# Attention scores kept in reversed query order, so that the relative-position bias is loaded without a flip

## The chip, the cores and the metric

One core of a Trainium2 chip runs the whole program. The time is the device time of one launch in microseconds; the kernel before was run three times. The engines are TensorE (PE, its weight loads PEld), VectorE (DVE), ScalarE (ACT), GpSimd (POOL) and the DMA queues, mostly fed by SyncE (SP).

## What is computed

One layer of a decoder trunk over 256 tokens of width 2048. The projection has 18512 columns; three branches (a spatial gate, a short convolution, sparse attention) are gated, projected, merged and projected back. The change touches the attention branch alone:

```python
rel = jax.nn.relu(jnp.einsum('bqhd,bsd->bqsh', iqb, ik))
score = jnp.einsum('bqsh,bqh->bqs', rel, iwb)
score = jnp.where(causal, score, NEG_INF)
_, idx = lax.top_k(score, topk)                  # 64 keys per query
dist = qpos[None, :, None] - idx
bias = rel_bias[t5_bucket(dist)]                 # depends on t - s alone
logits = einsum(q, k_sel) * scale + bias         # 8 heads of 128
p = jax.nn.softmax(logits, axis=-1)
out = einsum(p, v_sel)
```

The kernel computes it densely: the keys outside the top 64 get -1e30 added through a mask. The bias of a head is a Toeplitz matrix (it depends on the distance), so it is built from a table of one row per head.

## The kernel before, in words

The order of every engine's work is written out by hand, with semaphores. The weights come in pieces of 256 rows by 512 columns (`raw`, a ring of 4). ScalarE casts each piece to fp32r (`wh`, L341), VectorE subtracts to get the rest (`wl`, L567), and TensorE makes a *product* of it (`product`, L886): for 2 token tiles and 2 row blocks, three matmuls each (high by high, high by low, low by high, L898 to L900), 12 in all. Eight products (g = 0 to 7) fill a section of 512 columns; then ScalarE moves token tile 0 out of PSUM and VectorE tile 1 (`move`). After product n both engines prepare piece n + 4 (`split_ahead`): ScalarE waits for the product's end (`sub_used`), VectorE for ScalarE's cast.

The sections run in phases. Phase 1 (L954) has 4 sections. Phase 2 (L964) has 8 and beside them the indexer: `iq_s` is transposed after product 1 (L971), the scores' matmuls come after product 3 (L977, L978), VectorE sums them into `score` with the head weights `iw` (L649). Then come the top-k steps on VectorE and the mask. Phase 5 (L989) has 8 sections, and beside each runs one attention head: after product 1 q and k are transposed (L996), after product 2 the logits (L1000, L1001), on VectorE at g = 3 bias and maximum (L690 to L697), on ScalarE at g = 4 the exponentials with their row sums (L457), on TensorE after product 4 three transposes of `prob` (L1006), on VectorE at g = 5 their copy to `prob_t` (L700) and the reciprocal of the row sums (L703), on TensorE after product 6 the product with V (L1011 to L1013), on VectorE at g = 7 the division by the row sum together with the gate (L709). What VectorE has at g stands in its program ahead of `split_ahead` of g, and so behind the subtraction of g - 1.

The bias: TensorE makes a table of 8 by 512 (L947) from `rel_bias` and a one-hot matrix; GpSimd stores it to DRAM (L303) and loads it back skewed (L305), row p starting at element p. That gives every tile's rows in reverse order of the queries. Between phases 1 and 2 TensorE turns them round by four matmuls with the reversed identity `flip_s` (L961), and ScalarE copies the result to `bias` (L412). `iw` is transposed at the start (L950) and copied by L402.

Of the kernel before, what the change touches and what calls it, by code (L numbers as in the profile page):

```python
# [34 lines left out]
MAX_DISTANCE = 128  # L35
TAPS = 3
EPS = 1e-6
NEG = -1e30
# [48 lines left out]
def trunk(nc, x, norm_g, w_in, a_ws, a_b, b_conv, p_a, p_b, p_c, w_o, rel_bias, final_g,  # L87
          identity, flip, buckets, out):
    table_dram = nc.dram_tensor("bias_table", (HEADS, N), F32).ap()
    rows = lambda w: w.rearrange("(k p) n -> p k n", p=P)  # L90
# [5 lines left out]
    with ExitStack() as ctx:  # L96
# [19 lines left out]
        ws_t = sb("ws_t", [P, KW, P])  # L116
        ident = sb("ident", [P, P])
        ik_t = sb("ik_t", [P, SEQ])
        iw = sb("iw", [P, T, IDX_HEADS])
# [39 lines left out]
        small = early[:, 0, 2048:2048 + P]  # L159
        onehot = early[0:BUCKETS, 0, 2560:2560 + N]  # L160
        rel = early[0:BUCKETS, 0, 3072:3072 + HEADS]
        table = early[0:HEADS, 0, 3584:3584 + N]
        flip_s = early[:, 0, 4096:4096 + P]
        iw_s = early[IDX_DIM:IKW, 0, 4608:4608 + SEQ]

        bias_rev = keep[:, 1, 8 * N:12 * N]
        bias = keep[:, 0, 8 * N:12 * N].rearrange("p (h s) -> p h s", h=HEADS)
# [44 lines left out]
        table_done, table_ready, table_stored = sem("table_done"), sem("table_ready"), sem("table_stored")  # L212
        bias_loaded, bias_done, bias_ready = sem("bias_loaded"), sem("bias_done"), sem("bias_ready")
        iq_ready, iqt_done, iqt_ready = sem("iq_ready"), sem("iqt_done"), sem("iqt_ready")
# [4 lines left out]
        soft_step, prob_ready, probt_done, probt_ready = sem("soft_step"), sem("prob_ready"), sem("probt_done"), sem("probt_ready")  # L219
        pv_done, yc_step = sem("pv_done"), sem("yc_step")  # L220
        cg_ready, cgt_done, conv_step = sem("cg_ready"), sem("cgt_done"), sem("conv_step")
# [70 lines left out]
        @block_.gpsimd  # L292
        def _(pool):
            pool.dma_start(rel, rel_bias).then_inc(small_loaded, 16)

            pool.dma_start(small[0:KW], a_b[0]).then_inc(small_loaded, 16)
            pool.dma_start(small[KW:KW + TAPS * KW], b_conv[0].rearrange("r (k c) -> (r k) c", c=P)).then_inc(small_loaded, 16)
            pool.dma_start(onehot, buckets).then_inc(small_loaded, 16)
            pool.dma_start(flip_s, flip).then_inc(small_loaded, 16)
            pool.dma_start(ws_s.rearrange("p (g s) -> p g s", g=KW), a_ws[0].rearrange("g t s -> t g s")).then_inc(small_loaded, 16)  # L300

            pool.wait_ge(table_ready, 1)
            pool.dma_start(table_dram, table).then_inc(table_stored, 16)  # L303
            pool.wait_ge(table_stored, 16)
            pool.dma_start(bias_rev.rearrange("p (h s) -> p h s", h=HEADS),  # L305
                           bass.AP(table_dram.tensor, 0, [[1, P], [N, HEADS], [1, SEQ]])).then_inc(bias_loaded, 16)

            pool.wait_ge(small_ready, 4)
            pool.affine_select(out=ws_t[:], in_=ws_t[:], compare_op=ALU.is_ge, fill=0.0, base=0,
                               pattern=[[0, KW], [1, P]], channel_multiplier=-1).then_inc(ws_masked, 1)  # L310

            pool.wait_ge(score_step, 1 + 4 * HEADS)
            for i, c in enumerate((0, SEQ)):
                pool.affine_select(out=score[:, c:c + P], in_=score[:, c:c + P], compare_op=ALU.is_ge, fill=NEG,
                                   base=0, pattern=[[-1, P]], channel_multiplier=1).then_inc(score_masked, 1)

            pool.wait_ge(mask_ready, 1)
            for c in (0, SEQ):
                pool.affine_select(out=mask[:, c:c + P], in_=mask[:, c:c + P], compare_op=ALU.is_ge, fill=NEG,
                                   base=0, pattern=[[-1, P]], channel_multiplier=1).then_inc(bias_masked, 1)  # L320
            pool.wait_ge(bias_masked, 2)
            pool.wait_ge(bias_ready, 4)
            for h in range(HEADS):

                pool.tensor_tensor(bias_m[:, h, 0:P], bias[:, h, P:SEQ], mask[:, 0:P], ALU.add).then_inc(bias_masked, 1)
                pool.tensor_tensor(bias_m[:, h, P:], bias[:, h], mask[:, P:], ALU.add).then_inc(bias_masked, 1)


            pool.wait_ge(fg_loaded, 16)
            for j in range(4):  # L330
                for t in range(T if j < 3 else 1):
                    c = slice(j * N, (j + 1) * N)
                    pool.wait_ge(xo_ready[t], j + 1)
                    pool.tensor_tensor(y_out[:, t, c], x_o[:, t, c], fg_all[:, c], ALU.mult).then_inc(xf_ready, 1)  # L334

        @block_.scalar
        def _(act):
# [61 lines left out]
            act.wait_ge(table_done, 1)  # L399
            act.copy(table, bank[4][0:HEADS]).then_inc(table_ready, 1)  # L400
            act.wait_ge(iwt_done, 1)
            act.copy(iw[:], bank[5][:, 0:T * IDX_HEADS].rearrange("p (t h) -> p t h", t=T)).then_inc(iw_ready, 1)  # L402

# [5 lines left out]

            act.wait_ge(bias_done, 1)  # L410
            for i in range(4):
                act.copy(keep[:, 0, (8 + i) * N:(9 + i) * N], bank[i]).then_inc(bias_ready, 1)  # L412

            with act.Fori(0, 8) as c:
# [148 lines left out]
        def _(dve):  # L563
# [122 lines left out]
            with dve.Fori(0, 8) as c:  # L686
                for g in range(SUB):
                    if g == 3:
# [8 lines left out]
                        dve.tensor_scalar(nmax, tmp2, -1.0, None, ALU.mult).then_inc(soft_step, 1)  # L697
                    if g == 5:
                        dve.wait_ge(probt_done, c + 1)
                        dve.tensor_copy(prob_t, bank[2][:, 0:384]).then_inc(probt_ready, 1)  # L700

                        dve.wait_ge(prob_ready, 2 * c + 2)
                        dve.reciprocal(rrow, rowsum).then_inc(yc_step, 1)  # L703
                    if g == 7:
                        dve.wait_ge(pv_done, c + 1)
                        dve.wait_ge(yc_step, 3 * c + 1)
                        for t in range(T):
                            here = keep[:, t, bass.ds(CZ * N + c * P, P)]
                            dve.scalar_tensor_tensor(here, bank[3][:, t * P:(t + 1) * P], rrow[:, t:t + 1], here,  # L709
                                                     ALU.mult, ALU.mult).then_inc(yc_step, 1)  # L710
                    if g == SUB - 1:
                        move(0, SUB5 + SUB * c + g, chunk(keep, AZ + c, 1))
                    split_ahead(SUB5, c, SUB, g)

            dve.wait_ge(silu_ready, 3)
# [169 lines left out]
        def _(pe):  # L885
# [19 lines left out]

            def transpose(dst, src):
                return pe.transpose(dst, src, ident[:])  # L907

# [34 lines left out]
            for i in range(2):  # L943
                for j in range(4):
                    mm = transpose(bank[2 + i][:, j * P:(j + 1) * P], ws_s[:, (4 * i + j) * P:(4 * i + j + 1) * P])
                mm.then_inc(small_done, 1)
            pe.matmul(bank[4][0:HEADS], rel, onehot, start=True, stop=True).then_inc(table_done, 1)  # L947
            pe.wait_ge(iws_ready, 1)
# [8 lines left out]

            pe.wait_ge(bias_loaded, 16)
            pe.wait_ge(iw_ready, 1)
            for i in range(4):  # L960
                mm = pe.matmul(bank[i], flip_s, bias_rev[:, i * N:(i + 1) * N], start=True, stop=True)  # L961
            mm.then_inc(bias_done, 1)

            with pe.Fori(0, 8) as c:  # L964
                for g in range(SUB):
                    product(SUB2 + SUB * c + g, (SUB1 + g) % RING, g, g == SUB - 1, hh, hl, KS * g, CH2 + c, free=evac)
                    if g == 1:
                        pe.wait_ge(bias_ready, 4)
                        pe.wait_ge(iq_ready, c + 1)
                        for t in range(T):  # L970
                            mm = transpose(bank[0][:, t * P:(t + 1) * P], iq_s[:, t])  # L971
                        mm.then_inc(iqt_done, 1)
# [16 lines left out]
            with pe.Fori(0, 8) as c:  # L989
                for g in range(SUB):  # L990
                    product(SUB5 + SUB * c + g, (SUB1 + g) % RING, g, g == SUB - 1, hh, hl, KS * g, CH5 + c, free=evac)
                    if g == 1:
                        pe.wait_ge(qk_ready, 2 * c + 2)
                        for w in range(2):
                            for t in range(T):
                                mm = transpose(bank[0][:, (2 * w + t) * P:(2 * w + t + 1) * P], qk_s[:, w, t])  # L996
                        mm.then_inc(qkt_done, 1)
                    if g == 2:
# [3 lines left out]
                                  stop=True).then_inc(logit_done, 1)  # L1002
                    if g == 4:
                        pe.wait_ge(prob_ready, 2 * c + 2)
                        for i in range(3):
                            mm = transpose(bank[2][:, i * P:(i + 1) * P], prob[:, i * P:(i + 1) * P])  # L1006
                        mm.then_inc(probt_done, 1)
                    if g == 6:
                        pe.wait_ge(probt_ready, c + 1)
# [104 lines left out]
def _constants():  # L1114
# [5 lines left out]
    eye = np.eye(P, dtype=np.float32)  # L1120
    dist = np.maximum(SEQ - 1 - np.arange(N), 0)
    exact = BUCKETS // 2
# [19 lines left out]
```

## Time and profile before

| | |
|---|---|
| median of 3 runs | 1085.26 us (1084.38 to 1085.74) |
| profiled execution, its own time | 1084.17 us |
| its span | 1082.4 us |
| TensorE busy | 1066.7 us |
| VectorE, ScalarE, GpSimd busy | 603.8, 509.1, 32.4 us |
| DMA moved | 203.08 MB |

The span runs from the first to the last instruction that the profiler saw; the own time of the execution has 1.8 us around it. Busy times overlap between engines. A busy share says how much an engine had to do, and the chain of waits says which of them set the end.

### The profile page before, as it was taken

To read this page: it belongs to the slowest core of one execution; us is meant where nothing else is said; L and a number is where in the kernel's file an instruction comes from. 1 tells how busy PE (TensorE), PEld (TensorE's weight loads), DVE (VectorE), ACT (ScalarE), POOL (GpSimd) and SP (SyncE) were. 2 spreads that over 40 slices of the span, in tenths; PEclk is the share of its full clock that TensorE was granted. 3 is DMA by queue.
4 is the path that set the end of the run, shared out by engine and by line. 5 is a ranking of instruction groups with operands and counts; after the bars stand their busy time and mean duration, and the time that the engine had idled before them with its cause. 6 is when DMAs were issued, how large, how long until landed. Compare 5 with 4: busy or idle time off the path is not lost.

```text
span 1082.4 us, 14857 instructions
## 1 busy us (share of the span) xinstructions
PE 1066.7 (99%) x4888; PEld 880.8 (81%) x4888; DVE 603.8 (56%) x724; ACT 509.1 (47%) x627; POOL 32.4 (3%) x40
## 2 busy tenths in 40 slices
PE   7999999999999999999999999999999999999997
PEld 6888788878888888888888888888888888888886
DVE  6444455544566544655555565555555566656455
ACT  7444444444454444654554454444445544544444
POOL 1000000000001300000000000000000000000003
PEclk9999999999999999999999999999999999999999
DMA  7766566666666666666666666666666555566553
GB/s 231 251 193 194 158 191 177 185 181 183 174 193 189 195 193 194 176 175 181 172 171 176 175 186 179 190 180 188 180 189 175 184 191 188 180 224 236 194 193 138
DMA packets 104697, 203.08 MB, mean 188 GB/s; under 512 B 8340, under 2 KB 8504, under 8 KB 104288
## 3 DMA queue, kind: packets, MB, share of 16 engines
q1 hardware_dynamic: 103744, 200.43, 61.7%
q0 software_dynamic: 608, 1.74, 0.5%
q10 hardware_dynamic: 320, 0.60, 0.1%
q8 instruction: 13, 0.21, 0.1%
q14 instruction: 12, 0.10, 0.0%
HBM read 200.63 MB, written 2.11 MB: 187 GB/s over the span
## 4 chain that ended last, share of the span: by engine, by line
PE 97%; DVE 1%; DMA 1%; ACT 0%; issue 0%; SPq 0%; DVEq 0%; ACTq 0%
PE psum L898 31%; PE psum L900 31%; PE psum L899 31%; PE psum L907 2%; DMA keep<-x 1%; DVE hl L624 0%; PE psum L978 0%; PE psum L1001 0%; PE psum L1027 0%; PE psum L961 0%; PE psum L977 0%; PE psum L1013 0%; PE psum L1012 0%; PE psum L1000 0%; PE psum L1011 0%
## 5 line engine op out<-in xcount | busy, mean ns | idle before, releaser
L567 DVE TENSOR_TENSOR wl<-raw,wh 128x1024 fp32r<-128x1024 f32 (+1 forms) x370 | 454.8, 1230 | 438.1 <-ACT wh L341 438.0
L341 ACT CAST wh<-raw 128x1024 fp32r<-128x1024 f32 (+1 forms) x370 | 388.4, 1051 | 535.1 <-PE psum L900 532.8
L898 PE MATMUL psum<-wh,hh 128*128 128x512 f32 x1272 | 505.0, 397 | 0.0
L900 PE MATMUL psum<-wh,hl 128*128 128x512 f32 x1272 | 496.7, 390 | 0.0
L899 PE MATMUL psum<-wl,hh 128*128 128x512 f32 x1272 | 496.0, 390 | 0.0
L898 PEld LDWEIGHTS psum<-wh,hh 128*128 128x128 f32 x1272 | 239.2, 188 | 50.8 <-issue 2.9
L900 PEld LDWEIGHTS psum<-wh,hl 128*128 128x128 f32 x1272 | 239.0, 188 | 50.4
L899 PEld LDWEIGHTS psum<-wl,hh 128*128 128x128 f32 x1272 | 239.3, 188 | 48.0 <-issue 0.2
L898 PE MATMUL psum<-wh,yh 128*128 128x512 f32 x192 | 75.1, 391 | 0.0
L900 PE MATMUL psum<-wh,yl 128*128 128x512 f32 x192 | 74.8, 390 | 0.0
L899 PE MATMUL psum<-wl,yh 128*128 128x512 f32 x192 | 74.8, 390 | 0.0
L898 PEld LDWEIGHTS psum<-wh,yh 128*128 128x128 f32 x192 | 36.1, 188 | 7.5 <-DVE yl L750 0.2
L900 PEld LDWEIGHTS psum<-wh,yl 128*128 128x128 f32 x192 | 36.1, 188 | 7.5
L899 PEld LDWEIGHTS psum<-wl,yh 128*128 128x128 f32 x192 | 36.1, 188 | 7.4
L334 POOL TENSOR_TENSOR keep<-keep 128x512 f32<-128x512 f32 x7 | 10.0, 1474 | 700.8 <-DMA keep<-final_g 700.8
L907 PEld LDWEIGHTS psum<-ident,keep 128*128 128x128 f32 x168 | 21.6, 146 | 5.2 <-DVE keep L611 0.5
L907 PE MATMUL psum<-ident,keep 128*128 128x128 f32 x168 | 25.5, 281 | 0.3 <-DVE keep L611 0.3
L576 DVE COPY keep<-psum 128x512 f32 (+1 forms) x24 | 16.6, 691 | 11.5 <-PE psum L900 11.5
L351 ACT COPY keep<-psum 128x512 f32 (+1 forms) x24 | 14.1, 587 | 13.5 <-PE psum L900 13.5
L507 ACT ACTIVATE keep<-keep (+1 forms) x12 | 12.7, 1055 | 0.0
L649 DVE SCALAR_TENSOR_TENSOR keep<-keep,iw 128x128 f32<-128x128 f32 (+1 forms) x32 | 11.9, 414 | 1.1
L576 DVE COPY early<-psum 128x512 f32 x12 | 8.3, 692 | 5.6 <-PE psum L900 5.6
(151 smaller groups left out, 380.5 us busy)
## 6 DMA issues: line engine op xcount, KB each, us to landing
raw<-w_in SPq DMA_DIRECT2D x288, 512.0 KB, 3.6
raw<-w_o SPq DMA_DIRECT2D x32, 512.0 KB, 3.6
raw<-p_c SPq DMA_DIRECT2D x16, 512.0 KB, 3.6
raw<-p_a SPq DMA_DIRECT2D x16, 512.0 KB, 4.2
raw<-p_b SPq DMA_DIRECT2D x16, 512.0 KB, 4.1
keep<-x SPq DMA_DIRECT2D x4, 512.0 KB, 6.1
keep<-x SPq DMA_DIRECT2D x1, 2048.0 KB, 9.3
keep<-bias_table POOLq DMA_DIRECT2D x1, 1024.0 KB, 7.4
```

The lines of the kernel that those rows point to most:

```text
L334: pool.tensor_tensor(y_out[:, t, c], x_o[:, t, c], fg_all[:, c], ALU.mult).then_inc(xf_ready, 1)
L341: act.copy(wh[:, slot, 0:width], raw[:, slot, 0:width]).then_inc(high_split, 1)
L351: act.copy(dst, acc[0]).then_inc(evac[0], 1)
L507: act.activation(here, here, ACT.Sigmoid).then_inc(sig_ready, 1)
L567: dve.tensor_tensor(wl[:, slot, 0:width], raw[:, slot, 0:width], wh[:, slot, 0:width].bitcast(F32), ALU.subtract).then_inc(low_split, 1)
L576: dve.tensor_copy(dst, acc[1]).then_inc(evac[1], 1)
L649: dve.scalar_tensor_tensor(score[:, s], relu[:, h, s], iw[:, t, bass.ds(2 * c + h, 1)], score[:, s], ALU.mult, ALU.add).then_inc(score_ste ...
L898: pe.matmul(dst[t], h, w_h[:, j], start=start, stop=False)
L899: pe.matmul(dst[t], h, w_l[:, j], start=False, stop=False)
L900: mm = pe.matmul(dst[t], l, w_h[:, j], start=False, stop=stop)
L907: return pe.transpose(dst, src, ident[:])
```

## The change

The scores, the logits, the mask and the probabilities of a token tile are kept with their queries in reverse order, as the skewed load delivers the bias. The transposes that feed them (`iq_s`, q) use the reversed identity in place of the identity, and so do the transposes of the probabilities, which restores the order. `iw` is reversed by one small matmul between phases 1 and 2; the four bias matmuls and copies are gone, and the load writes `bias` itself. The table shrinks from 512 to 384 columns. The causal masks are mirrored. Since the row sums are in reverse order and the product with V is not, VectorE now normalises `prob` before it is transposed, and the transposes and the product with V come one product later each; the gate stays at the end as one operation.

```diff
             pool.wait_ge(table_stored, 16)
-            pool.dma_start(bias_rev.rearrange("p (h s) -> p h s", h=HEADS),
-                           bass.AP(table_dram.tensor, 0, [[1, P], [N, HEADS], [1, SEQ]])).then_inc(bias_loaded, 16)
+            pool.dma_start(bias, bass.AP(table_dram.tensor, 0, [[1, P], [SKEW, HEADS], [1, SEQ]])).then_inc(bias_loaded, 16)
...
                 pool.affine_select(out=score[:, c:c + P], in_=score[:, c:c + P], compare_op=ALU.is_ge, fill=NEG,
-                                   base=0, pattern=[[-1, P]], channel_multiplier=1).then_inc(score_masked, 1)
+                                   base=P - 1, pattern=[[-1, P]], channel_multiplier=-1).then_inc(score_masked, 1)
...
-            act.copy(table, bank[4][0:HEADS]).then_inc(table_ready, 1)
+            act.copy(table, bank[4][0:HEADS, 0:SKEW]).then_inc(table_ready, 1)
             act.wait_ge(iwt_done, 1)
-            act.copy(iw[:], bank[5][:, 0:T * IDX_HEADS].rearrange("p (t h) -> p t h", t=T)).then_inc(iw_ready, 1)
+            act.copy(iw_n, bank[5][:, 0:T * IDX_HEADS]).then_inc(iwn_ready, 1)
...
-            act.wait_ge(bias_done, 1)
-            for i in range(4):
-                act.copy(keep[:, 0, (8 + i) * N:(9 + i) * N], bank[i]).then_inc(bias_ready, 1)
-
+            act.wait_ge(iwf_done, 1)
+            act.copy(iw[:], bank[5][:, 0:T * IDX_HEADS].rearrange("p (t h) -> p t h", t=T)).then_inc(iw_ready, 1)
+            act.wait_ge(table_stored, 16)
...
                     if g == 5:
+                        dve.wait_ge(prob_ready, 2 * c + 2)
+                        dve.reciprocal(rrow, rowsum).then_inc(yc_step, 1)
+                        dve.wait_ge(yc_step, 2 * c + 1)
+                        for t, s in enumerate((slice(0, P), slice(P, 384))):
+                            dve.tensor_scalar(prob[:, s], prob[:, s], rrow[:, t:t + 1], None, ALU.mult).then_inc(norm_prob, 1)
+                    if g == 7:
                         dve.wait_ge(probt_done, c + 1)
                         dve.tensor_copy(prob_t, bank[2][:, 0:384]).then_inc(probt_ready, 1)
-
-                        dve.wait_ge(prob_ready, 2 * c + 2)
-                        dve.reciprocal(rrow, rowsum).then_inc(yc_step, 1)
-                    if g == 7:
-                        dve.wait_ge(pv_done, c + 1)
-                        dve.wait_ge(yc_step, 3 * c + 1)
-                        for t in range(T):
-                            here = keep[:, t, bass.ds(CZ * N + c * P, P)]
-                            dve.scalar_tensor_tensor(here, bank[3][:, t * P:(t + 1) * P], rrow[:, t:t + 1], here,
-                                                     ALU.mult, ALU.mult).then_inc(yc_step, 1)
                     if g == SUB - 1:
                         move(0, SUB5 + SUB * c + g, chunk(keep, AZ + c, 1))
                     split_ahead(SUB5, c, SUB, g)
+                    if g == SUB - 1:
+                        dve.wait_ge(pv_done, c + 1)
+                        dve.tensor_tensor(block(keep, CZ, c), bank[3][:, 0:SEQ].rearrange("p (t s) -> p t s", t=T),
+                                          block(keep, CZ, c), ALU.mult).then_inc(yc_step, 1)
...
-            pe.matmul(bank[4][0:HEADS], rel, onehot, start=True, stop=True).then_inc(table_done, 1)
+            pe.matmul(bank[4][0:HEADS, 0:SKEW], rel, onehot, start=True, stop=True).then_inc(table_done, 1)
...
-            pe.wait_ge(bias_loaded, 16)
-            pe.wait_ge(iw_ready, 1)
-            for i in range(4):
-                mm = pe.matmul(bank[i], flip_s, bias_rev[:, i * N:(i + 1) * N], start=True, stop=True)
-            mm.then_inc(bias_done, 1)
+            pe.wait_ge(iwn_ready, 1)
+            pe.matmul(bank[5][:, 0:T * IDX_HEADS], flip_s[:], iw_n, start=True, stop=True).then_inc(iwf_done, 1)
...
                         for t in range(T):
-                            mm = transpose(bank[0][:, t * P:(t + 1) * P], iq_s[:, t])
+                            mm = transpose(bank[0][:, t * P:(t + 1) * P], iq_s[:, t], flip_s)
...
-                                mm = transpose(bank[0][:, (2 * w + t) * P:(2 * w + t + 1) * P], qk_s[:, w, t])
+                                mm = transpose(bank[0][:, (2 * w + t) * P:(2 * w + t + 1) * P], qk_s[:, w, t],
+                                               ident if w else flip_s)
...
-                    if g == 4:
-                        pe.wait_ge(prob_ready, 2 * c + 2)
+                    if g == 5:
+                        pe.wait_ge(norm_prob, 2 * c + 2)
                         for i in range(3):
-                            mm = transpose(bank[2][:, i * P:(i + 1) * P], prob[:, i * P:(i + 1) * P])
+                            mm = transpose(bank[2][:, i * P:(i + 1) * P], prob[:, i * P:(i + 1) * P], flip_s)
                         mm.then_inc(probt_done, 1)
-                    if g == 6:
+                    if g == 7:
                         pe.wait_ge(probt_ready, c + 1)
```

VectorE in the attention loop, from the subtraction of g = 4 (L567 before, L566 now: the changed file is one line shorter here) to that of g = 6 and what follows it. Before:

```order
L567 TENSOR_TENSOR wl<-raw,wh 128x1024
L700 COPY keep<-psum 128x384
L702 ISA
L703 RECIPROCAL stats<-stats 128x2
L566 REGISTER_ALU
L567 TENSOR_TENSOR wl<-raw,wh 128x1024
L566 REGISTER_ALU
L567 TENSOR_TENSOR wl<-raw,wh 128x1024
L706 ISA
L709 ISA
L709 SCALAR_TENSOR_TENSOR keep<-psum,stats,keep 128x128
```

And now:

```order
L566 TENSOR_TENSOR wl<-raw,wh 128x1024
L698 ISA
L699 RECIPROCAL stats<-stats 128x2
L700 REGISTER_ALU
L702 TENSOR_SCALAR keep<-keep,stats 128x128
L702 TENSOR_SCALAR keep<-keep,stats 128x256
L565 REGISTER_ALU
L566 TENSOR_TENSOR wl<-raw,wh 128x1024
L565 REGISTER_ALU
L566 TENSOR_TENSOR wl<-raw,wh 128x1024
L705 COPY keep<-psum 128x384
```

The copy of the transposed probabilities has moved behind two more subtractions, and two multiplications stand in its old place.

TensorE at the end of one head's eight products, just ahead of the loop's branch. Before, the last product ends the loop:

```order
L898 MATMUL psum<-wh,hh 128x512
L899 MATMUL psum<-wl,hh 128x512
L900 MATMUL psum<-wh,hl 128x512
L989 REGISTER_ALU
L989 COMPARE_AND_BRANCH
```

And now:

```order
L897 MATMUL psum<-wh,hh 128x512
L898 MATMUL psum<-wl,hh 128x512
L899 MATMUL psum<-wh,hl 128x512
L1008 ISA
L1008 MATMUL psum<-early,keep 128x128
L1009 MATMUL psum<-early,keep 128x128
L1010 ISA
L1010 MATMUL psum<-early,keep 128x128
L985 REGISTER_ALU
L985 COMPARE_AND_BRANCH
```

The product with V has gone from between products 6 and 7 to behind product 7.

## Rows read from the trace of the kernel before

**Rows 1.** The page: TensorE's busy time and share; its granted clock in 40 slices.
```profile
PE 1066.7 (99%) x4888; PEld 880.8 (81%) x4888; DVE 603.8 (56%) x724; ACT 509.1 (47%) x627; POOL 32.4 (3%) x40
...
PEclk9999999999999999999999999999999999999999
```

**Rows 2.** The page: the chain that ended last, shares of the span.
```profile
PE 97%; DVE 1%; DMA 1%; ACT 0%; issue 0%; SPq 0%; DVEq 0%; ACTq 0%
```

**Rows 3.** Waits: who for whom, us in total, times, longest.
```profile
ACT wh L341 <- PE psum L900: 532.8, 350, 2.3
DVE wl L567 <- ACT wh L341: 438.0, 330, 5.0
```

**Rows 4.** Timeline between phases 1 and 2: start, length, engine, line, operation.
```profile
112.34 0.39 PE L900 MATMUL psum<-wh,hl 128*128 128x512 f32 x1
...
116.23 0.40 PE L899 MATMUL psum<-wl,hh 128*128 128x512 f32 x1
```

**Rows 5.** The chain in order of time: start, length, what.
```profile
24.29 0.95 PE psum L947 x2
25.24 0.22 PE psum L950 x2
...
437.21 0.44 PE psum L907 x4
...
461.23 0.44 PE psum L907 x4
```

**Rows 6.** Timeline of the second head, products 4 to 6; then of the last.
```profile
470.15 0.39 PE L900 MATMUL psum<-wh,hl 128*128 128x512 f32 x1
...
470.58 1.05 ACT L341 CAST wh<-raw 128x1024 fp32r<-128x1024 f32 x1 [0.78 <-PE psum L900]
...
471.67 1.23 DVE L567 TENSOR_TENSOR wl<-raw,wh 128x1024 fp32r<-128x1024 f32 x1 [1.49 <-ACT wh L341]
...
472.81 0.55 DVE L700 COPY keep<-psum 128x384 f32<-128x384 f32 x1
...
473.24 0.39 PE L900 MATMUL psum<-wh,hl 128*128 128x512 f32 x1
...
475.96 0.39 PE L900 MATMUL psum<-wh,hl 128*128 128x512 f32 x1
...
614.21 0.39 PE L900 MATMUL psum<-wh,hl 128*128 128x512 f32 x1
...
616.87 0.55 DVE L700 COPY keep<-psum 128x384 f32<-128x384 f32 x1
```

**Rows 7.** Groups by form, VectorE: busy us, mean ns of one, idle before.
```profile
L671 DVE TENSOR_SCALAR keep<-keep 128x384 f32<-128x384 f32 x1 | 0.4, 353 | 0.0
...
L697 DVE TENSOR_SCALAR stats<-stats 128x2 f32<-128x2 f32 x8 | 1.4, 169 | 0.3
...
L703 DVE RECIPROCAL stats<-stats 128x2 f32<-128x2 f32 x8 | 1.2, 155 | 0.0
...
L611 DVE TENSOR_SCALAR keep<-keep,stats 128x512 f32<-128x512 f32 x8 | 3.3, 481 | 0.1
...
L709 DVE SCALAR_TENSOR_TENSOR keep<-psum,stats,keep 128x128 f32 x16 | 4.8, 343 | 0.0
...
L725 DVE TENSOR_SCALAR early<-psum,conv_t 128x256 f32<-128x256 f32 x8 | 3.8, 478 | 0.0
```

**Rows 8.** Timeline at 345 us, where TensorE waits for a move.
```profile
345.05 0.68 DVE L576 COPY keep<-psum 128x512 f32<-128x512 f32 x1
...
345.61 0.39 PE L900 MATMUL psum<-wh,hl 128*128 128x512 f32 x1
...
346.13 0.39 PE L899 MATMUL psum<-wl,hh 128*128 128x512 f32 x1
```

**Rows 9.** Transposes, line L907: ns min/median/max, first and last start.
```profile
L907 PE MATMUL psum<-ident,keep x168: 269/272/422, 10.4 to 992.4; 128*128 128x128 f32 x168
...
L907 PE MATMUL psum<-ident x18: 421/422/475, 6.5 to 10.2; 128*128 128x128 f32 x18
```

More of the change, by code:

```diff
@@ L36 @@
 TAPS = 3
+SKEW = 3 * P
 EPS = 1e-6
@@ L88, in trunk @@
           identity, flip, buckets, out):
-    table_dram = nc.dram_tensor("bias_table", (HEADS, N), F32).ap()
+    table_dram = nc.dram_tensor("bias_table", (HEADS, SKEW), F32).ap()
     rows = lambda w: w.rearrange("(k p) n -> p k n", p=P)
@@ L117, in trunk @@
         ident = sb("ident", [P, P])
+        flip_s = sb("flip_s", [P, P])
         ik_t = sb("ik_t", [P, SEQ])
@@ L159, in trunk @@
         small = early[:, 0, 2048:2048 + P]
-        onehot = early[0:BUCKETS, 0, 2560:2560 + N]
+        onehot = early[0:BUCKETS, 0, 2560:2560 + SKEW]
         rel = early[0:BUCKETS, 0, 3072:3072 + HEADS]
-        table = early[0:HEADS, 0, 3584:3584 + N]
-        flip_s = early[:, 0, 4096:4096 + P]
+        table = early[0:HEADS, 0, 3584:3584 + SKEW]
+        iw_n = early[:, 0, 4096:4096 + T * IDX_HEADS]
         iw_s = early[IDX_DIM:IKW, 0, 4608:4608 + SEQ]
-        bias_rev = keep[:, 1, 8 * N:12 * N]
         bias = keep[:, 0, 8 * N:12 * N].rearrange("p (h s) -> p h s", h=HEADS)
@@ L212, in trunk @@
         table_done, table_ready, table_stored = sem("table_done"), sem("table_ready"), sem("table_stored")
-        bias_loaded, bias_done, bias_ready = sem("bias_loaded"), sem("bias_done"), sem("bias_ready")
+        bias_loaded, iwn_ready, iwf_done = sem("bias_loaded"), sem("iwn_ready"), sem("iwf_done")
         iq_ready, iqt_done, iqt_ready = sem("iq_ready"), sem("iqt_done"), sem("iqt_ready")
@@ L219, in trunk @@
         soft_step, prob_ready, probt_done, probt_ready = sem("soft_step"), sem("prob_ready"), sem("probt_done"), sem("probt_ready")
-        pv_done, yc_step = sem("pv_done"), sem("yc_step")
+        pv_done, yc_step, norm_prob = sem("pv_done"), sem("yc_step"), sem("norm_prob")
         cg_ready, cgt_done, conv_step = sem("cg_ready"), sem("cgt_done"), sem("conv_step")
@@ L298, in _ @@
             pool.dma_start(onehot, buckets).then_inc(small_loaded, 16)
-            pool.dma_start(flip_s, flip).then_inc(small_loaded, 16)
+            pool.dma_start(flip_s[:], flip).then_inc(small_loaded, 16)
             pool.dma_start(ws_s.rearrange("p (g s) -> p g s", g=KW), a_ws[0].rearrange("g t s -> t g s")).then_inc(small_loaded, 16)
@@ L319, in _ @@
                 pool.affine_select(out=mask[:, c:c + P], in_=mask[:, c:c + P], compare_op=ALU.is_ge, fill=NEG,
-                                   base=0, pattern=[[-1, P]], channel_multiplier=1).then_inc(bias_masked, 1)
+                                   base=P - 1, pattern=[[-1, P]], channel_multiplier=-1).then_inc(bias_masked, 1)
             pool.wait_ge(bias_masked, 2)
-            pool.wait_ge(bias_ready, 4)
+            pool.wait_ge(bias_loaded, 16)
             for h in range(HEADS):
@@ L904, in product, with transpose @@
                     mm.then_inc(sub_used, 1)
-            def transpose(dst, src):
-                return pe.transpose(dst, src, ident[:])
+            def transpose(dst, src, order=ident):
+                return pe.transpose(dst, src, order[:])
             pe.wait_ge(ident_loaded, 16)
@@ L967, in _ @@
                     if g == 1:
-                        pe.wait_ge(bias_ready, 4)
+                        pe.wait_ge(iw_ready, 1)
                         pe.wait_ge(iq_ready, c + 1)
                         for t in range(T):
-                            mm = transpose(bank[0][:, t * P:(t + 1) * P], iq_s[:, t])
+                            mm = transpose(bank[0][:, t * P:(t + 1) * P], iq_s[:, t], flip_s)
                         mm.then_inc(iqt_done, 1)
@@ L1120, in _constants @@
     eye = np.eye(P, dtype=np.float32)
-    dist = np.maximum(SEQ - 1 - np.arange(N), 0)
+    dist = np.maximum(SEQ - 1 - np.arange(SKEW), 0)
     exact = BUCKETS // 2
```

## The prediction

> **What bounds the kernel now.** I read the engines' shares first [rows 1]: TensorE is busy for 99% of the span with the digit 9 for its granted clock in each of the 40 slices. The chain that ended last says the same [rows 2]: 97% of it is TensorE. The table of waits [rows 3] is the mirror image: ScalarE waits 532.8 us for TensorE's products and VectorE 438.0 us for ScalarE's casts, while TensorE waits for nobody between its products. So a microsecond less of TensorE work is a microsecond less of time, work on the other engines is free while it stays in those waits, and any point at which TensorE has to wait is paid in full. A product of one weight piece is 12 matmuls of 0.227 us: the last matmul of product 5 in a head of the attention stage starts at 473.24 and that of product 6 at 475.96, 2.72 us later [rows 6]. After each product ScalarE casts the next piece and VectorE subtracts it, and VectorE's small steps stand in one line with those subtractions.
>
> I measure from the start of a product's last matmul, and call L4 that of product 4, and so on. The sum is made against the profiled execution, which took 1084.17 us (span 1082.4). That is 1.1 us under the median of the runs, 1085.26; I add the 1.1 at the end. A measurement of this kernel can tell about 0.2%, 2.2 us, from no change.
>
> **What is removed from TensorE.** (1) The four bias matmuls are eight passes. The product before them starts its last matmul at 112.34, and the second matmul after them starts at 116.23: 3.89 us, where two steps of 0.227 take 0.45 [rows 4]. They cost 3.44 us of TensorE, and the chain holds them. (2) The table matmul goes from 512 to 384 columns: its two passes are 0.95 us of the chain [rows 5], a quarter of it is 0.24. The ScalarE copy behind it and the four bias copies are not on the path, since TensorE never waited for them.
>
> **What is added to TensorE between the phases.** One matmul of 32 columns in two passes. The trace has none. From above: two of the eight bias passes, 0.86 (3.44 / 4). From below: the two passes of 16 columns of L950 take 0.22, and nothing in the trace is cheaper, so no gain. I take 0.22, the nearest in width [rows 5]. Its input is copied by ScalarE where L402 stood, a whole phase of four sections before TensorE asks, so it brings no wait. The way back, one more small copy on ScalarE, is due only after product 1 of the next phase. The transposes with the reversed identity keep their count, their shape and their stationary side (the data is loaded, the identity streams), so they cost what they cost: nothing changes. The two multiplications of the old gate become one, beside TensorE, and the bias load keeps its place in GpSimd's queue and its size and is first read after the selection of the keys, two phases later: nothing. So the phases before attention give back 3.44 + 0.24 - 0.22 = 3.46 us.
>
> **What is moved in the attention loop.** Eight heads, each beside eight products. Two hand-overs change.
>
> (3) The transposes of the probabilities came after product 4 and waited only for the exponentials, which end before that product does (ScalarE is idle for 0.78 us before the cast at 470.58). Now they come after product 5 and wait for the normalised probabilities, and the normalisation stands on VectorE *behind* the subtraction that follows product 4. Its chain: L4 = 470.15; ScalarE's cast starts at 470.58 (+0.43); the subtraction starts at 471.67 (+1.09); the next VectorE operation starts at 472.81 (+1.14) [rows 6]. From there: the reciprocal 0.15 [rows 7], 0.04 until a dependent operation starts (the cast ends at 471.63, the subtraction starts at 471.67), and two multiplications by a per-partition scalar, 128 and 256 columns wide. None of this width is in the trace. The 384-column one with constants takes 353 ns and the 2-column one 169, so 0.48 ns a column; the 512-column one with a pointer takes 481, about 66 ns more than that line gives. So 0.30 and 0.36 us, and as neighbours without a wait overlap by 0.09 (a subtraction of 1.23 us is followed after 1.14), 0.21 + 0.36 = 0.57. Together the last multiplication ends 2.66 + 0.15 + 0.04 + 0.57 = 3.42 us after L4, which is 0.70 after L5 = L4 + 2.72. TensorE wants the data at L5. What such a lateness costs is shown at 345 us [rows 8]: the copy ends at 345.73, 0.12 after the last matmul, and the second matmul behind it starts at 346.13 instead of 346.06, so the stall is the lateness less 0.05. **0.65 us a head.** Bounds: if each cost no more than the 2-column operation (0.17, so 0.08 + 0.17) it would be 0.33; with the forms that read PSUM (343 and 478 ns, so 0.25 + 0.48) 0.81 [rows 7].
>
> The Trainium skill (VectorE: DVE Perf Modes, "The TRN2 errata") prices an SBUF operation in this mode at 58 cycles plus half its columns, an estimate of 127 and 194 ns for the two; by it the pair would take 0.23 us in place of 0.57, the stall would be 0.34 us shorter and the whole forecast 2.7 us lower. The same formula gives 260 ns for the 384-column operation, which took 353 [rows 7], so the row decides.
>
> (4) The product with V came after product 6; now it comes after product 7 and waits for the copy of the transposed probabilities, which has moved on VectorE from before product 5's subtraction to *behind product 6's*. By the same steps the copy starts L6 + 2.66 and takes 0.55 [rows 6]: it ends at L6 + 3.21, 0.49 after L7. The stall is **0.44 us a head**, between 0.40 and 0.49 (the 0.05 counted twice or not at all). This second one doesn't depend on the first, since both are counted from TensorE's own last product.
>
> Nothing makes these up later in the head: the move out of PSUM and the gate run beside the next product, and the next products' pieces lie four ahead. Queued behind the stalls are only more products. So 8 x (0.65 + 0.44) = 8.7 us are lost, between 5.8 (8 x 0.73) and 10.4 (8 x 1.30).
>
> **The sum.** 1084.17 - 3.46 + 8.72 = 1089.4 us for a profiled execution, 1090.5 against the median. With the bounds, the 0.86 among them, it is 1087.6 to 1092.8. The expected gain is there; it is spent more than twice over on two hand-overs placed half a microsecond too early.
>
> **Rivals.**
> *Both hand-overs hidden (faster).* One mechanism: VectorE's steps end before TensorE arrives, and only the matmuls removed remain: 1085.26 - 3.5 = 1081.8. It decides where each chain is shorter than 2.72 us plus the 0.05 of slack; the first would need to shrink by 0.65 and the second by 0.44. For it: the waits before show VectorE idle for 438 us. Against it: that idle time lies before the subtraction, not behind it, and the start times 0.43, 1.09 and 1.14 repeat in the last head (614.21 to 616.87, 2.66 in all) [rows 6]. Chance 0.08.
>
> *One of the two hidden (no change that can be told).* If the multiplications are much shorter than I read, or the transposes' loads start early and absorb a wait, one stall of about 0.65 or 0.44 us a head stays: 5.2 or 3.5 us lost against 3.5 won, 1085.3 to 1087.0. Against it: the second stall rests on durations that are all in the trace. Chance 0.10.
>
> *A slower clock on top (slower still).* The pauses, sixteen of about half a microsecond, could let TensorE's clock fall. At the low level a warm-up transpose takes 422 ns where later ones take 272, and the 18 of them stand 0.22 us apart (6.5 to 10.2), where four of the later ones take 0.44 in all [rows 5, 9]. If one product in each head ran at half speed, that would be another 8 x 2.7 = 22 us, about 1112. The clock's digit did not fall with the 0.2 us pause at 345.6 [rows 1, 8], and I see nothing that would make 0.6 us different. The Trainium skill (TensorE: Matmul & The Clock Gate, "A second HAM failure mode: psum-queue depth-cycling") tells of a kernel whose short pauses between groups of matmuls made the clock oscillate; by that rule this rival would come true, and no run here shows it. Chance 0.02. *That the change doesn't do what it says* can be left out: the order of instructions shows the four matmuls gone and both waits moved.
>
> **How the numbers follow.** Forecast 0.80, both hidden 0.08, one hidden 0.10, clock 0.02. Slower by over 0.2% (above 1087.4) is the forecast with the clock case, 0.82; within 0.2% the case of one hidden, 0.10; faster 0.08. The range is the forecast's own, 1087.6 to 1092.8, drawn down to 1086.5 for the upper half of the one-hidden case; beyond it lie the rest of that case, the gain and the clock case.
>
> **What would show it.** Right: TensorE's transposes of the probabilities preceded by an idle time of about 0.5 to 0.7 us in each head with VectorE's multiplication as its end, the first matmul with V preceded by 0.4 with VectorE's copy; the loop of one head 24.02 us (from 437.21 to 461.23 [rows 5]) now 25.1; the bias matmuls' stretch 3.4 shorter, so that the attention stage begins 3.5 us sooner and ends about 5 us later. Wrong: heads of 24.0 us (both hidden), heads of 24.4 to 24.7 (one), or multiplications far from 0.30 and 0.36.

## The result and the profile after

| | before | changed |
|---|---|---|
| median of 5 runs | 1084.91 us (1084.38 to 1085.74) | 1090.28 us (1089.99 to 1090.51) |
| profiled execution, own time; span | 1084.17; 1082.4 | 1090.28; 1088.5 |
| ratio | | 1.0052 (95% interval 1.0040 to 1.0063) |

The change made the kernel slower by about 5.4 us by these medians. The two profiled spans differ by 6.1, and the 21 later runs of the kernel before, with a median of 1084.42, make the difference 5.9; five runs of it don't tell these apart. The page of the changed kernel, in the lines that answer to [rows 1, 2] (the engines' busy times, TensorE's granted clock in 40 slices, the chain that ended last), and below them its table of waits, in the lines on TensorE that the change brought:

```profile
PE 1066.3 (98%) x4882; PEld 876.2 (80%) x4882; DVE 606.1 (56%) x732; ACT 508.1 (47%) x624; POOL 33.0 (3%) x40
...
PEclk9999999999999999999999999999999999999999
...
PE 92%; DVE 3%; ACT 2%; issue 1%; DMA 1%; SPq 0%; DVEq 0%; ACTq 0%
```

```profile
PEld psum L906 <- DVE keep L702: 6.1, 8, 0.8
PEld psum L1008 <- issue: 5.9, 8, 0.8
...
PE psum L906 <- DVE keep L702: 2.8, 8, 0.3
...
PE psum L1008 <- DVE keep L705: 2.6, 8, 0.3
```

TensorE's share of the chain fell from 97% to 92%, and VectorE, ScalarE and "issue" stand in it now. Two waits exist that did not, each eight times, once a head: the transposes of the probabilities (L906) wait for the normalisation (L702), and the product with V (L1008) for the copy (L705).

The chain in order of time tells where the 6.1 us of span went. The four transposes of q and k mark each head. Of the changed kernel, the first head, the second and the end of the last (the first operation of the same kind in the next phase):

```profile
433.67 0.44 PE psum L906 x4
...
459.01 0.44 PE psum L906 x4
...
635.40 0.44 PE psum L906 x4
```

Before, the same marks stood at 437.21 [rows 5] and, after eight heads of 24.01 us, at 629.29:

```profile
629.29 0.44 PE psum L907 x4
```

So the attention stage begins 3.54 us sooner and ends 6.11 us later: it takes 201.73 us for 192.08, **9.65 us more, 1.21 us a head**. What follows takes as long as before.

One head in the timeline of the changed kernel, second head, products 4 to 7. The columns are start, length, engine, line, operation and, in brackets, the idle time before it and who ended it. The counterparts are [rows 6]; four rows of the kernel before that they lack stand below:

```profile
467.95 0.39 PE L899 MATMUL psum<-wh,hl 128*128 128x512 f32 x1
...
468.38 1.05 ACT L341 CAST wh<-raw 128x1024 fp32r<-128x1024 f32 x1 [0.78 <-PE psum L899]
...
469.47 1.23 DVE L566 TENSOR_TENSOR wl<-raw,wh 128x1024 fp32r<-128x1024 f32 x1 [1.50 <-ACT wh L341]
...
470.61 0.16 DVE L699 RECIPROCAL stats<-stats 128x2 f32<-128x2 f32 x1
470.67 0.39 PE L899 MATMUL psum<-wh,hl 128*128 128x512 f32 x1
470.80 0.55 DVE L702 TENSOR_SCALAR keep<-keep,stats 128x128 f32<-128x128 f32 x2
...
471.41 0.55 PE L906 MATMUL psum<-flip_s,keep 128*128 128x128 f32 x3 [0.35 <-DVE keep L702]
...
472.03 0.40 PE L898 MATMUL psum<-wl,hh 128*128 128x512 f32 x1
...
474.34 0.39 PE L899 MATMUL psum<-wh,hl 128*128 128x512 f32 x1
...
474.84 1.05 ACT L341 CAST wh<-raw 128x1024 fp32r<-128x1024 f32 x1 [2.69 <-PE psum L899]
...
475.93 1.23 DVE L566 TENSOR_TENSOR wl<-raw,wh 128x1024 fp32r<-128x1024 f32 x1 [2.52 <-ACT wh L341]
...
477.06 0.39 PE L899 MATMUL psum<-wh,hl 128*128 128x512 f32 x1
477.07 0.55 DVE L705 COPY keep<-psum 128x384 f32<-128x384 f32 x1
...
477.78 0.48 PE L1008 MATMUL psum<-early,keep 128*128 x2 [0.33 <-DVE keep L705]
...
478.83 0.40 PE L898 MATMUL psum<-wl,hh 128*128 128x512 f32 x1
```

```profile
470.39 0.49 PE L907 MATMUL psum<-ident,keep 128*128 128x128 f32 x3
470.95 0.39 PE L899 MATMUL psum<-wl,hh 128*128 128x512 f32 x1
...
476.19 0.38 PE L1011 MATMUL psum<-early,keep 128*128 x2
...
477.09 0.40 PE L899 MATMUL psum<-wl,hh 128*128 128x512 f32 x1
```

Read it from the last matmul of each product. L4 is 467.95, L5 470.67, and the second multiplication ends at 471.35, 0.68 us after L5. From L5 to the second matmul behind the transposes (472.03) it takes 1.36 us, where before the same group took 0.80 (470.15 to 470.95): the first stall is **0.56 us**. L6 is 474.34, L7 477.06, and the copy ends at 477.62, 0.56 late. From L7 to 478.83 it takes 1.77 us, before 1.13 (475.96 to 477.09): the second stall is **0.64 us**. Together 1.20, eight times 9.6. The first head is the longest, 25.34 us between its marks for 25.24 in the second: from its L7 (451.69) to the second matmul behind the product with V (453.62) it takes 1.93 where the second head takes 1.77.

Note what the bracket does *not* say. It gives 0.35 and 0.33 of idle time, and the waits' table 2.8 + 2.6 for TensorE's matmuls and 6.1 + 5.9 for its weight loads, 5.4 and 12.0 in all. The loss is 9.65, between the two: the record of a matmul lasts 0.39 us where its neighbours follow every 0.227, and a load is normally done ahead. Only distances between starts give the price.

### The profile page after: what moved, and what is told of

Read it like the earlier page. It is cut to its first block, busy times and chain, and to the rows that moved or that the text cites. A ratio compares the mean times of both kernels' runs of the same rounds, so it can differ in the third digit from the quotient of the medians.

```text
span 1088.5 us, 14841 instructions
## 1 busy us (share of the span) xinstructions
PE 1066.3 (98%) x4882; PEld 876.2 (80%) x4882; DVE 606.1 (56%) x732; ACT 508.1 (47%) x624; POOL 33.0 (3%) x40
## 4 chain that ended last, share of the span: by engine, by line
PE 92%; DVE 3%; ACT 2%; issue 1%; DMA 1%; SPq 0%; DVEq 0%; ACTq 0%
PE psum L897 29%; PE psum L899 29%; PE psum L898 29%; PE psum L906 2%; ACT wh L341 2%; DVE wl L566 1%; DMA keep<-x 1%; PE psum L1008 0%; DVE keep L705 0%; DVE hl L623 0%; PE psum L998 0%; PE psum L974 0%; PE psum L1024 0%; PE psum L973 0%; DVE keep L702 0%
## 5 line engine op out<-in xcount | busy, mean ns | idle before, releaser
L566 DVE TENSOR_TENSOR wl<-raw,wh 128x1024 fp32r<-128x1024 f32 (+1 forms) x370 | 454.2, 1229 | 447.5 <-ACT wh L341 447.1
L906 PE MATMUL psum<-ident,keep 128*128 128x128 f32 x112 | 15.9, 273 | 1.8 <-DVE keep L610 1.8
L906 PEld LDWEIGHTS psum<-ident,keep 128*128 128x128 f32 x112 | 13.1, 140 | 3.9 <-DVE keep L610 2.0
L906 PEld LDWEIGHTS psum<-flip_s,keep 128*128 128x128 f32 x56 | 6.9, 139 | 8.2 <-DVE keep L702 6.1
L906 PE MATMUL psum<-flip_s,keep 128*128 128x128 f32 x56 | 10.4, 279 | 2.8 <-DVE keep L702 2.8
```

Of the source, the lines that this page charges most:

```text
L566: dve.tensor_tensor(wl[:, slot, 0:width], raw[:, slot, 0:width], wh[:, slot, 0:width].bitcast(F32), ALU.subtract).then_inc(low_split, 1)
L906: return pe.transpose(dst, src, order[:])
```

## The experiments

Seven kernels. The first four ask whether the two waits are the whole loss and whether VectorE's place in line sets them. The other three move the consumer in place of the producer, put the hand-overs into the old kernel, and price the bias part alone. All differences between them are far below 2%, but the runs of the first six lie within 0.6 us of each other, those of the last and of the kernel before within 1.3. The kernel before was timed beside each group (1084.42 and 1084.46 us).

### Normalise one step earlier

```diff
-                    if g == 5:
+                    if g == 4:
                         dve.wait_ge(prob_ready, 2 * c + 2)
                         dve.reciprocal(rrow, rowsum).then_inc(yc_step, 1)
```

> The changed kernel with one move: VectorE normalises the probabilities at g = 4, ahead of the subtraction that follows product 4, instead of at g = 5 behind it. My theory (two hand-overs come late, the first by VectorE's place in line): the stall before the transposes, 0.56 us a head in the profile of the changed kernel, goes, the one before the product with V (0.64) stays. Time 1090.3 - 8 x 0.56 = 1085.8 us, heads of 24.65 us. Rival (the two multiplications cost by their work, wherever they stand, or by competing for VectorE): no change, 1090.3.

Measured: 1085.53 us (1085.33 to 1085.82), 4.75 less than the changed kernel, ratio to before 1.0010 (1.0001 to 1.0019). Only one of the two waits is left. The same two multiplications in front of the subtraction cost nothing, so it is their place and not their work that costs.

### Copy one step earlier

```diff
-                    if g == 7:
+                    if g == 6:
                         dve.wait_ge(probt_done, c + 1)
                         dve.tensor_copy(prob_t, bank[2][:, 0:384]).then_inc(probt_ready, 1)
```

> The changed kernel with one move: VectorE copies the transposed probabilities at g = 6, behind the subtraction of g = 5, instead of at g = 7. My theory: the stall before the product with V, 0.64 us a head, goes and the first stays: 1090.3 - 8 x 0.64 = 1085.2 us, heads of 24.6 us. Rival (the product with V is dear after product 7 for a reason of its own, for instance since the next head's first product queues behind it): 1090.3.

Measured: 1085.15 us (1084.91 to 1085.26), 5.13 less, ratio to before 1.0006 (0.9997 to 1.0015). The product with V is not dear behind product 7; it was the copy that was late.

### Both

> Both moves. My theory: no stall is left in the attention loop, heads of 24.0 us as before the change, and only the gain of the bias part remains: 1090.3 - 8 x 1.2 = 1080.6 us, faster than both kernels (ratio to before 0.9960). Rival (the reversed transposes or the place of the bias cost something of their own): heads above 24.1 us and a time near 1084 or more.

Measured: **1080.54 us** (1080.28 to 1080.86), ratio to before 0.9964 (0.9951 to 0.9978): faster than both kernels. The gains of the two moves, 4.75 and 5.13, make 9.88 when added and 9.74 together, so the stalls were independent. Its page has the old chain again:

```profile
PE 1062.9 (99%) x4882; PEld 878.6 (81%) x4882; DVE 607.1 (56%) x732; ACT 507.8 (47%) x624; POOL 33.0 (3%) x40
...
PE 97%; DVE 1%; DMA 1%; ACT 0%; issue 0%; SPq 0%; DVEq 0%; ACTq 0%
```

And its chain in order of time has the first and the ninth mark 192.08 us apart, the same as before the change to the hundredth:

```profile
433.73 0.44 PE psum L906 x4
...
625.81 0.44 PE psum L906 x4
```

Its timeline shows why there is room. The reciprocal and the multiplications stand in the gap in which VectorE waited for ScalarE's cast anyway, more than two microseconds before the transposes, and the subtraction behind them still starts as soon as the cast is done:

```profile
466.60 0.16 DVE L699 RECIPROCAL stats<-stats 128x2 f32<-128x2 f32 x1
466.80 0.55 DVE L702 TENSOR_SCALAR keep<-keep,stats 128x128 f32<-128x128 f32 x2
468.18 1.22 DVE L566 TENSOR_TENSOR wl<-raw,wh 128x1024 fp32r<-128x1024 f32 x1 [0.83 <-ACT wh L341]
...
469.62 0.49 PE L906 MATMUL psum<-flip_s,keep 128*128 128x128 f32 x3
```

### One more operation in VectorE's line

```diff
                     if g == 5:
+                        dve.memset(spare[:], 0.0).then_inc(spare_done, 1)
                         dve.wait_ge(prob_ready, 2 * c + 2)
```

> The changed kernel with one more VectorE operation in line ahead of the normalisation at g = 5, a memset of 128 x 256 into a spare tile that nobody reads (about 0.27 us by the 384-column one of 0.38, so 0.18 to 0.27 of delay). My theory: the first stall grows by just that delay, 0.56 to 0.75 or 0.83, and the time by 8 times it: 1091.8 to 1092.5. Rival (the stall is not set by VectorE's line): 1090.3, since VectorE is idle for most of the head.

Measured: 1091.97 us (1091.77 to 1092.27), 1.69 more than the changed kernel, 0.21 a head. The timeline of the second head:

```profile
468.30 0.39 PE L902 MATMUL psum<-wh,hl 128*128 128x512 f32 x1
...
471.02 0.39 PE L902 MATMUL psum<-wh,hl 128*128 128x512 f32 x1
471.04 0.27 DVE L700 MEMSET spare<- 128x256 f32 x1
471.23 0.11 DVE L702 RECIPROCAL stats<-stats 128x2 f32<-128x2 f32 x1
471.37 0.55 DVE L705 TENSOR_SCALAR keep<-keep,stats 128x128 f32<-128x128 f32 x2
...
472.60 0.40 PE L901 MATMUL psum<-wl,hh 128*128 128x512 f32 x1
```

L4 is 468.30 and L5 471.02. The second multiplication ends at 471.92, 3.62 us after L4, where the changed kernel takes 3.40 (467.95 to 471.35). From L5 to the second matmul behind the transposes it is 1.58 us, where it was 1.36. So 0.22 us enter VectorE's line there and 0.22 come out as time, while VectorE is busy for 56% of the span.

### The consumer later, VectorE untouched

```diff
-                    if g == 5:
+                    if g == 6:
                         pe.wait_ge(norm_prob, 2 * c + 2)
```

> The changed kernel with VectorE untouched and TensorE's three transposes of the probabilities put after product 6 instead of after product 5: the consumer is moved, not the producer. My theory: the first stall (0.56) is gone, since the normalised data is there more than two microseconds earlier; the transposes (0.35 us) now stand between product 6 and product 7 and so cover part of the second lateness, 0.64 - 0.35 = 0.29 us a head is left. Time 1090.3 - 8 x (0.56 + 0.35) = 1083.0 us. Rival (what was won came only from a lighter or earlier VectorE): 1090.3; and if the two stalls don't interact: 1085.8.

Measured: 1082.94 us (1082.75 to 1083.19), ratio to before 0.9986 (0.9977 to 0.9995). With 1083.0 forecast, the transposes do cover part of the second lateness. They stand without a wait, and the first matmul with V, in the second head, waits only for the rest of the copy's lateness:

```profile
472.72 0.49 PE L906 MATMUL psum<-flip_s,keep 128*128 128x128 f32 x3
...
475.23 0.55 DVE L705 COPY keep<-psum 128x384 f32<-128x384 f32 x1
...
475.57 0.39 PE L899 MATMUL psum<-wh,hl 128*128 128x512 f32 x1
...
475.93 0.48 PE L1008 MATMUL psum<-early,keep 128*128 x2
```

The copy ends at 475.78, 0.21 us after the last matmul of product 7, where it was 0.56. The chain has the first and the ninth mark at 433.68 and 628.08, 194.40 us apart, so 0.29 us a head are still lost to this lateness of 0.21.

### The hand-overs alone, in the kernel before

The attention loop of the changed kernel with unreversed transposes in the kernel before. Its four bias matmuls and copies stay.

> The kernel before with the changed attention loop's hand-overs alone: normalisation at g = 5, transposes after product 5, copy at g = 7, product with V after product 7; the bias is still turned round by four matmuls and no transpose is reversed. My theory: all the loss is in the hand-overs and none in the reversed order: 1084.4 + 8 x 1.2 = 1094.1 us. Rival (the reversed identity or the new place of the bias is what costs): about 1084.4.

Measured: 1093.92 us (1093.77 to 1094.15), 9.46 above the kernel before timed beside it, ratio 1.0086 (1.0071 to 1.0102). The reversed order has no part in the loss that could be told from these runs.

### The old bias part with the early loop

> The run before this one with both VectorE steps early (normalisation at g = 4, copy at g = 6): the old bias part with a loop that has no stall. My theory: 1084.4 us, the time of the kernel before within 0.5 us, so that the difference to the version with both steps early and the new bias part (1080.54) is the price of the bias part alone, 3.5 to 3.9 us. Rival (normalising before the transposes costs or saves something of its own in the loop): off 1084.4 by a microsecond or more.

Measured: 1084.40 us (1083.90 to 1085.18), ratio to before 0.9999 (0.9990 to 1.0008). The normalisation before the transposes costs and saves nothing of its own that these runs could show. Against the version with both steps early, 1080.54, the bias part is worth 3.86 us by the medians and 3.7 by the spans (1082.6 and 1078.9). Each median has a few tenths of its own, so this does not tell 3.9 from 3.5.

## Why the prediction was right, step by step

The forecast was 1090.5 with heads of 25.1 us; measured were 1090.28 and 25.22 in the mean. The mechanism is the one that was forecast: matmuls saved between the phases, and two hand-overs that come late by VectorE's place in line.

**The closeness of the total is luck.** The sum itself was 1089.4 for a profiled execution, and the profiled execution took 1090.28: 0.9 us short, since the stage lost 9.65 us and not 8.72. The 1.1 us added on top came from a median of three runs, 1085.26. The later medians of the same kernel are 1084.91, 1084.42 and 1084.46, which leave 0.2 to 0.7 of it. One error hid the other.

**The bias matmuls, 3.44 us, and the table, 0.24.** The timeline of the changed kernel has the small matmul (L958) in their place:

```profile
111.96 0.39 PE L899 MATMUL psum<-wh,hl 128*128 128x512 f32 x1
...
112.19 0.30 PE L958 MATMUL psum<-early,flip_s 128*128 128x32 f32 x2
...
112.64 0.40 PE L898 MATMUL psum<-wl,hh 128*128 128x512 f32 x1
```

From 111.96 to 112.64 it is 0.68 where 0.45 would be undisturbed: 0.23 for the reversal of `iw`, forecast 0.22. The table's two passes are 0.74 in the chain for 0.95 [rows 5], 0.21 less, forecast 0.24. The whole came to 3.54 us at the start of the attention stage, forecast 3.46. Of it 0.16 is not the change's: the table's matmul itself starts at 24.13 where it started at 24.29 [rows 5]. The two stretches that the change touches give 3.21 (3.89 less 0.68) and 0.21, 3.42 together.

**VectorE's line.** The three steps from L4 to the reciprocal (0.43, 1.09, 1.14) are there to the hundredth (467.95, 468.38, 469.47, 470.61). The multiplications, worked out as 0.30 and 0.36 us from forms of other widths, took 0.29 and 0.35 (groups by form of the changed kernel, busy us and mean ns of one behind the bar):

```profile
L702 DVE TENSOR_SCALAR keep<-keep,stats 128x256 f32<-128x256 f32 x8 | 2.8, 348 | 0.0
L702 DVE TENSOR_SCALAR keep<-keep,stats 128x128 f32<-128x128 f32 x8 | 2.3, 286 | 0.3
```

The lateness was 0.68, forecast 0.70. By the formula of the Trainium skill (VectorE: DVE Perf Modes, "The TRN2 errata") the estimate for them was 127 and 194 ns; they took 286 and 348, so the measurement decides against it.

**Two terms were mis-sized, and they partly cancel.** *The first stall* was taken as the lateness less 0.05, so 0.65; it was 0.56, 0.12 less than its lateness. *The second* was taken as 0.44 and was 0.64, outside its bounds of 0.40 to 0.49. Of the 0.20, 0.07 is the lateness itself: ScalarE's cast after product 6 starts 0.50 us behind L6 and not 0.43. That was to be seen in the trace before, too, where the cast after product 6 starts 0.50 us behind L6 = 475.96, and I carried the 0.43 of product 4 over:

```profile
476.46 1.05 ACT L341 CAST wh<-raw 128x1024 fp32r<-128x1024 f32 x1 [1.74 <-PE psum L900]
```

The trace has a difference at just that place. L340 is the line of `split_ahead` on which ScalarE waits for the product's end. Between L6 (474.34) and the cast at 474.84 it has a register instruction of that line, 37 ns long; before the cast after product 4 there is none. (An engine's name with a q stands for its instruction sequencer; behind the count come the shortest, median and longest ns, then the first and last start.)

```profile
L340 ACTq FUSED_REGOPS  x1: 37/37/37, 474.8 to 474.8; - x1
```

The cast after product 2 has such an instruction and the same lag (464.03 to 464.54 before, 0.51), and so it is in all eight heads. That this instruction makes the 0.07 us is read from the agreement and wasn't tried by itself. The other 0.13 is the price of a late start. The bound took it from one place with a 512-column matmul behind it, where the stall was the lateness less 0.05; here it is the lateness plus 0.08. The prediction's bound, the 0.05 "counted twice or not at all", was too narrow: no row of a product with V that starts late stood behind it.

Part of that difference can be seen. The first transpose's weight load starts 0.06 us after the data is there (471.35 to 471.41). The first load of the product with V starts 0.15 after (477.62 to 477.77), and between the two stands a register instruction of its line, L1008, 60 ns long. The kernel before has the same instruction (its L1011), but at 473.4, 2.6 us ahead of the load at 475.96; where nothing is late, TensorE's instruction stream has it done in advance. The changed kernel's row, then the one before:

```profile
L1008 PEldq FUSED_REGOPS  x1: 60/60/60, 477.7 to 477.7; - x1
```

```profile
L1011 PEldq FUSED_REGOPS  x1: 60/60/60, 473.4 to 473.4; - x1
```

With both steps early it stands at 472.6 and the load at 475.20, and no stall is left. The rest comes behind the start: from the first matmul with V to the second of the next product it takes 1.05 us (477.78 to 478.83), before 0.90 (476.19 to 477.09); for the transposes it is 0.62 (471.41 to 472.03) and 0.56 (470.39 to 470.95). The loop's branch stands in that stretch too, but how much it costs is open, and none of this was tried by itself.

**The signs.** The multiplications are near 0.30 and 0.36, the stage begins 3.5 us sooner, and VectorE's operations end both waits, as was written down. The idle times were given as 0.5 to 0.7 and 0.4 us; TensorE's rows show 0.35 and 0.33, for the reason told with the profile. The stage was to end about 5 us later and ended 6.11 later, which is the second stall again.

**The rivals.** Both hidden and one hidden are refuted by the two waits, which stand eight times each. The condition given for the first, a shift of 0.65 and 0.44 us, is what the version with both steps early fulfils, and it gave the rival's time: 1080.54 measured, 1081.8 forecast from a median of 1085.26; below the kernel before timed beside it, 1084.42, it is 3.9 us, forecast 3.5. The clock stayed. For the attention stage of the changed kernel the table by stretches (the stretch and its length, TensorE's matmuls busy, its loads, VectorE, ScalarE, GpSimd, granted clock, DMA share, GB/s) gives:

```profile
434.00:636.00 202.00, 196.61 (x907) 159.08 (x907) 108.94 (x147) 101.18 (x139) 0.00 (x0) 1.00 0.53 166
```

Sixteen pauses in 202 us left the granted clock at 1.00, the upper of its two levels. So the rule of the Trainium skill (TensorE: Matmul & The Clock Gate, "A second HAM failure mode: psum-queue depth-cycling") did not come into force here.

## What to carry to other kernels

Where one engine is busy for 99% of the time, cost a moved step by the clock of the hand-over: when is the producer's last instruction done, counted from an event on the bound engine, and when does that engine ask. A helper engine that is busy for half the time is still late if the step stands behind work that itself waits for the bound engine; put it into the gap ahead of that wait. And a change that saves on one side and moves hand-overs on the other should be tried with the hand-overs alone, since here a gain of 3.5 us and a loss of 9.7 looked like one loss of 6.

## What the runs showed of the hardware that was not expected

The price of a stall of TensorE is not its lateness but depends on what starts late: 0.12 us less for three transposes (0.68 late, 0.56 lost), 0.05 less for a 512-column product (0.12 late, 0.07 lost, one place), 0.08 more for the product with V (0.56 late, 0.64 lost; with the transposes moved, 0.21 late, 0.29 lost). And the lag from a product's last matmul to ScalarE's cast has two values, 0.43 and 0.50 us, the larger one where a register instruction of the waiting line stands ahead of the cast. TensorE has such an instruction ahead of the product with V as well: 2.6 us early where nothing is late (473.4 for a load at 475.96), but between the data and the load where the data is late, and there the load follows the data by 0.15 us, where that of the transposes follows by 0.06.
